# Laying the gate and up weights of 32 experts on partitions by rows 128 apart

## The edit

Gate and up of an expert are laid on the partitions by rows 128 apart: partition p holds rows p, p+128, and so on to p+896. The four rows of a half that go to one partition no longer lie side by side in memory, so a transfer of 2 MB that had 128 packets of 16 KB has 512 packets of 4 KB, one row each. The down weights keep their layout. The normed tokens are written in their natural order, without the permuting view. The router's weights (1024 rows of 128 bytes) are read by rows 128 apart as well. The gain of this norm is no longer loaded by a transfer of its own in the transposed order, but as 8 more rows of the small matrix of vectors that TensorE turns at the start.

```diff
-V_ALL = V_CONV + CONV_K * DC
+V_MOE = V_CONV + CONV_K * DC
+V_ALL = V_MOE + DC
...
-        g_moe = sb("g_moe", [P, DC])
+        g_moe = vecs[:, V_MOE:V_MOE + DC]
...
-            wg = io["w_exp_gate"][bass.ds(e, 1)].rearrange("e (p c) n -> p (e c) n", c=DC)
-            wu = io["w_exp_up"][bass.ds(e, 1)].rearrange("e (p c) n -> p (e c) n", c=DC)
+            wg = io["w_exp_gate"][bass.ds(e, 1)].rearrange("e (c p) n -> p (e c) n", c=DC)
+            wu = io["w_exp_up"][bass.ds(e, 1)].rearrange("e (c p) n -> p (e c) n", c=DC)
...
-                                 (V_BGATE, "b_gate", 2 * DC), (V_CONV, "conv_w", CONV_K * DC)):
+                                 (V_BGATE, "b_gate", 2 * DC), (V_CONV, "conv_w", CONV_K * DC),
+                                 (V_MOE, "norm_moe", DC)):
...
-            sp.dma_start(wr[:, :, :], io["router_w"].rearrange("(p c) e -> p c e", c=DC)).then_inc(s_wr, 16)
+            sp.dma_start(wr[:, :, :], io["router_w"].rearrange("(c p) e -> p c e", c=DC)).then_inc(s_wr, 16)
...
-            sp.dma_start(g_moe[:, :], io["norm_moe"].rearrange("(p c) -> p c", c=DC)).then_inc(s_wr, 16)
...
-                pe.wait_ge(s_vec, 16 * 5)
+                pe.wait_ge(s_vec, 16 * 6)
...
-            pe.wait_ge(s_wr, 48)
+            pe.wait_ge(s_wr, 32)
...
-            def norm(k, src, permuted=False):
+            def norm(k, src):
...
                 for tt in range(TT):
-                    dst, x = normed[:, tt, :], src(tt)
-                    if permuted:
-                        dst = dst.rearrange("t (c p) -> t c p", c=DC)
-                        x = x.rearrange("t (p c) -> t c p", c=DC)
-                    nc.vector.tensor_scalar(dst, x, rstd[:, tt:tt + 1], None, ALU.mult).then_inc(s_nrm, 1)
+                    nc.vector.tensor_scalar(normed[:, tt, :], src(tt), rstd[:, tt:tt + 1], None, ALU.mult).then_inc(s_nrm, 1)
...
-            norm(3, lambda tt: h[:, tt, :], permuted=True)
-            dve.wait_ge(s_wr, 48)
+            norm(3, lambda tt: h[:, tt, :])
+            dve.wait_ge(s_wr, 32)
```

## The program it belongs to

```python
u = rms_norm(h, norm_moe)                      # (256, 1024)
logits = u @ router_w + router_b               # (256, 32)
top_logit, top_idx = lax.top_k(logits, 4)
top_w = softmax(top_logit)
# for each expert e, on the tokens xblk that chose it:
gate = minimum(xblk @ w_exp_gate[e] + b_exp_gate[e], 7.0)
lin  = clip(xblk @ w_exp_up[e] + b_exp_up[e], -7.0, 7.0)
hdn  = gate * sigmoid(1.702 * gate) * (lin + 1.0)
y    = hdn @ w_exp_down[e] + b_exp_down[e]     # h += sum of top_w * y
```

## Where the time went without the edit

| what | us |
|---|---|
| time, median of 3 runs (1357.87 to 1358.22) | 1357.95 |
| the profiled execution's own time | 1361.22 |
| span of the profiled execution | 1359.3 |
| TensorE busy in the span | 1269.2 (93%) |
| VectorE busy | 373.3 (27%) |
| ScalarE busy | 289.2 (21%) |

### Its profile

How to read it: one execution, slowest core, us unless ns; L and a number is a source line. 1 busy time by engine, 2 the same in 40 slices (tenths; PEclk the granted TensorE clock), 3 DMA queues, 4 the chain that set the end, 5 groups by cost and what they waited for, 6 DMA issues and landing times.

```text
span 1359.3 us, 17441 instructions
## 1 busy us (share of the span) xinstructions
PE 1269.2 (93%) x7261; PEld 709.1 (52%) x7261; DVE 373.3 (27%) x589; ACT 289.2 (21%) x420; POOL 15.6 (1%) x30
## 2 busy tenths in 40 slices
PE   6999999999989999999999999999999899999896
PEld 5999999999945333333333333333333333333332
DVE  4445555667452111111111111111211111111111
ACT  4444545554440011000110101000001010001001
POOL 0000000010000000000000000000000000000000
PEclk9999999999997999999999999999999999999998
DMA  9654344285654999999999999999999999999993
GB/s 331 197 185 150 116 138 154 93 273 177 254 230 163 417 427 428 431 426 431 426 430 428 429 427 429 429 427 431 426 431 426 430 428 429 428 429 430 427 431 160
DMA packets 85474, 467.27 MB, mean 344 GB/s; under 512 B 4580, under 2 KB 58148, under 8 KB 60868
## 3 DMA queue, kind: packets, MB, share of 16 engines
q1 hardware_dynamic: 84980, 465.66, 84.0%
q0 software_dynamic: 320, 0.66, 0.2%
q10 hardware_dynamic: 144, 0.52, 0.1%
HBM read 465.77 MB, written 1.05 MB: 343 GB/s over the span
## 4 chain that ended last, share of the span: by engine, by line
PE 57%; DMA 36%; DVE 4%; issue 2%; ACT 1%; DVEq 0%; SPq 0%; ACTq 0%
PE ps L702 25%; PE ps L495 22%; DMA ring<-in_w_exp_up 16%; DMA ring<-in_w_exp_gate 15%; DMA slot<-in_w_exp_up 3%; DMA slot<-in_w_exp_gate 3%; PE ps L686 2%; PE ps L530 1%; PE ps L648 1%; PE ps L734 1%; DVE xg L1297 1%; DVE gates L1310 1%; PE ps L581 1%; ACT gates L969 1%; PE ps L511 1%
## 5 line engine op out<-in xcount | busy, mean ns | idle before, releaser
L702 PE MATMUL ps<-ring,xg 128*64 128x512 f32 x1536 | 348.0, 597 | 23.8 <-DMA ring<-in_w_exp_gate 18.5
L702 PEld LDWEIGHTS ps<-ring,xg 128*64 128x64 f32 x1536 | 103.2, 136 | 237.3 <-issue 181.6
L495 PE MATMUL ps<-xT_hi,cut 128*128 128x256 f32 x1024 | 187.3, 283 | 4.1 <-DVE xT_lo L1036 4.1
L702 PE MATMUL ps<-ring,gates 128*64 128x512 f32 x768 | 171.5, 595 | 11.0 <-ACT gates L969 11.0
L495 PEld LDWEIGHTS ps<-xT_hi,cut 128*128 128x128 f32 x1024 | 159.4, 190 | 4.5 <-ACT cut L826 4.5
L1044 DVE TENSOR_TENSOR cut<-ring,cut 128x1024 fp32r<-128x1024 f32 x108 | 128.0, 1228 | 73.8 <-ACT cut L826 73.6
L1232 DVE TENSOR_SCALAR bias_of<-const 128x128 fp32r<-128x128 f32 x33 | 9.5, 286 | 485.7 <-PE ps L702 485.7
L495 PE MATMUL ps<-xT_lo,cut 128*128 128x256 f32 x512 | 128.1, 282 | 0.0
L826 ACT CAST cut<-ring 128x1024 fp32r<-128x1024 f32 x108 | 107.8, 1049 | 81.9 <-PE ps L495 79.2
L702 PEld LDWEIGHTS ps<-ring,gates 128*64 128x64 f32 x768 | 53.3, 137 | 112.3 <-issue 95.7
L495 PEld LDWEIGHTS ps<-xT_lo,cut 128*128 128x128 f32 x512 | 97.4, 190 | 0.0
(11 more groups left out here) (201 smaller groups left out, 1173.9 us busy)
## 6 DMA issues: line engine op xcount, KB each, us to landing
ring<-in_w_exp_gate SPq DMA_DIRECT2D x48, 2048.0 KB, 33.0
ring<-in_w_exp_up SPq DMA_DIRECT2D x48, 2048.0 KB, 35.4
ring<-in_w_exp_down SPq DMA_DIRECT2D x48, 2048.0 KB, 34.5
ring<-in_w_in SPq DMA_DIRECT2D x30, 1024.0 KB, 5.2
qk<-in_w_exp_gate SPq DMA_DIRECT2D x8, 2048.0 KB, 32.1
slot<-in_w_exp_gate SPq DMA_DIRECT2D x8, 2048.0 KB, 34.4
qk<-in_w_exp_up SPq DMA_DIRECT2D x8, 2048.0 KB, 35.4
slot<-in_w_exp_up SPq DMA_DIRECT2D x8, 2048.0 KB, 35.4
```

What stands on the lines that cost most here:

```text
L495: last = nc.tensor.matmul(bank(b, j * T, T), s_, m_, start=(c == 0 and wp + xp == 0), stop=(c == DC - 1 and wp == 1))
L702: last = nc.tensor.matmul(bank(b)[half * SLOTS:(half + 1) * SLOTS, :], w0(part, j), rows(s)[:, j, half * 512:(half + 1) * 512], start=(row ...
```

## Measured

The edit cost 1.8% of the run time.

The kernel after takes 1382.93 us (median; 1382.73 to 1386.12) against 1358.09 us for the kernel before in the same comparison: 24.8 us more, a ratio of 1.018 (95% interval 1.0168 to 1.0193). It is slower, by a little under 2% and clear of the scatter.

A forecast was written before the change was run, and what follows sets the result against it. The prediction took DMA transfers to bound the kernel from about 436 to 1333 us. It summed +9 us for packets and -0.7 us for the norm to near +8 us, forecasting 1366 us, range 1355 to 1384 us.

The forecast's parts named there:

- the transfers bound the expert stage: From about 436 to 1333 us, DMA engines were said to be busy throughout at 429 GB/s and to bound the kernel.
- all of the lost rate is paid: Gate and up, 268 MB or 626 us, were taken as wholly on the path: 6.3 us per cent of rate lost.
- What a 4 KB packet carries: Rate for gate and up, read from loads of x and mem: 414 GB/s (23 us more) or 426 (4 us more).
- The upper reading: 426 GB/s in one microsecond of a load with 4 KB packets, 4 us more for gate and up; the prediction leaned here.
- The estimate from two packet sizes that was put at the slow end: For gate and up, from 1 KB and 16 KB packets: 8.8 ns fixed per packet, 411 GB/s at 4 KB, 27 us more.
- The norm's scaling without the permuting view: Before the routing, two scalings at 0.75 us instead of 1.12 us each: 0.7 us less.
- The router's 1,024 small packets and one more early vector load: At the kernel's start, these loads were said to add well under 1 us, as later pieces wait for TensorE anyhow.

## Looking back

### Why the prediction had the right sign and a third of the size

**The main cause.** The kernel reads 403 MB of expert weights through DMA engines that are busy throughout, and the change cuts the 268 MB of gate and up into 65,536 packets of 4 KB instead of 16,384 of 16 KB. Each further packet costs its engine 8 to 9 ns, and 3,072 further packets on each of 16 engines make the 24.8 us (1382.93 against 1358.09 us). The price is measured at 8, 4 and 2 KB, against the 16 KB of the kernel before; the added time is the ratio's excess times the time of the kernel before, except for the change itself, where the medians are subtracted:

| gate and up read as | further packets on each engine | ratio to the kernel before | us added | ns for each |
|---|---|---|---|---|
| 16 KB, rest of the change kept | 0 | 1.0002 (0.9991 to 1.0014) | 0.3 | |
| 8 KB, pieces 1 MB apart | 1,024 | 1.007 (1.0053 to 1.0086) | 9.5 | 9.3 |
| 4 KB, rows 512 KB apart (the change) | 3,072 | 1.018 (1.0168 to 1.0193) | 24.8 | 8.1 |
| 4 KB, rows 8 KB apart | 3,072 | 1.0203 (1.0186 to 1.022) | 27.6 | 9.0 |
| 2 KB, rows 512 KB apart | 7,168 | 1.0467 (1.045 to 1.0485) | 63.5 | 8.9 |

By the intervals the price is 7.0 to 11.4 ns at 8 KB, 7.4 to 9.7 ns over the two runs at 4 KB and 8.5 to 9.2 ns at 2 KB. With only the packets put back to 16 KB the whole loss is gone (first line), so nothing else in the change costs time that can be measured (the interval leaves room for 2 us).

**That the transfers bound the expert stage: right; that all of the lost rate is paid, at 6.3 us for each per cent: somewhat too dear.** The DMA share was 1.01 before and 1.02 after while the rate fell from 429 to 415 GB/s, and TensorE's waits for gate and up grew from 31.7 to 54.6 us. TensorE was busy for 284.4 of 300 us before, so it had room, but room on TensorE does not bring bytes sooner. In the 300 us from 600 us on, gate and up lost 4.9% of their rate (worked out below), which at 6.3 us for each per cent would be 31 us; 24.8 us were measured. Part of the difference is that this stretch is not the whole stage: from 436 to 480 us the kernel before moved 421 GB/s and the kernel after 417, so little was lost there, and the first seven places can be filled before the routing is known. Why the start runs otherwise was not tried. So this stretch alone makes a packet look dearer than whole runs do: 1.0 us more for an expert, over its 96 further packets on each engine, is about 10 ns.

**What a 4 KB packet carries: this step failed.** The prediction had two short readings of 4 KB packets, 414 GB/s (23 us more) and 426 GB/s (4 us more), leaned to the upper one and put the packets at 9 us, which is about 423 GB/s for gate and up. From the 415 GB/s of the stretch from 600 us, with the 4.19 MB of down taken at the 429 GB/s of before (9.8 of the 30.3 us), gate and up moved 8.39 MB in 20.5 us, 408 GB/s, and the kernel took 24.8 us more. The upper reading was one microsecond, from 275.90 us, of the load of mem, the 1 MB that the cross-attention reads in 4 KB packets. The microsecond ahead of it, and the half microseconds around both, in the kernel before (last two columns: DMA share, GB/s):

```profile
274.90:275.90 1.00, 0.61 (x5) 0.64 (x6) 0.85 (x3) 1.00 (x3) 1.00 (x3) 1.00 1.02 414
...
275.00:275.50 0.50, 0.21 (x2) 0.24 (x3) 0.50 (x2) 0.50 (x1) 0.50 (x2) 1.00 1.01 418
275.50:276.00 0.50, 0.50 (x6) 0.50 (x6) 0.35 (x2) 0.50 (x2) 0.50 (x2) 1.00 0.98 401
276.00:276.50 0.50, 0.50 (x7) 0.50 (x6) 0.50 (x1) 0.50 (x1) 0.50 (x2) 1.00 1.09 451
276.50:277.00 0.50, 0.50 (x6) 0.50 (x6) 0.50 (x1) 0.50 (x2) 0.50 (x2) 1.00 0.97 401
```

The full microsecond ahead reads 414, as the load of the tokens from 3 us on did, and the half microseconds scatter from 401 to 451 GB/s. A reading with a scatter of 50 cannot tell 411 from 429, and the share beside it (1.09 with the 451) shows that this half microsecond is credited with more than its length of packet time. The range reached up to 1384 us and so just took in the measured 1382.93 us; it did so only by the estimate at its slow end.

**The estimate from two packet sizes that was put at the slow end came nearest.** A straight line through packets of 1 KB (353 GB/s) and of 16 KB (429 GB/s) has 8.8 ns fixed for each packet and gives 411 GB/s at 4 KB and 27 us. Its points came from 10 and 300 us of transfers at a DMA share over 1. Measured were 408 GB/s and 24.8 us. Its rate is a little too high and its time 2 us too long; the second miss comes from taking all of the lost rate as paid, and part of the closeness in time is luck, as the two work against each other. The Trainium skill, "DMA: Bandwidth & Descriptors", section "Why small descriptors are slow (HBM only)", states a fixed overhead of about 3 cycles for each packet, beside 32 bytes of descriptor data for each operation, and calls joining descriptors worthwhile only up to 256 bytes. An estimate from that page's cycles (3 cycles at its 850 MHz, 3.5 ns) would be 11 us for this change. The runs disagree: 8 to 9 ns for each packet, and a loss that is clear at 8, 4 and 2 KB.

**The norm's scaling without the permuting view, put at 0.7 us less: right in size, too small to be seen in the time.** Two scalings took 1.42 us instead of 2.24 us, and the routing stood at 415.65 instead of 416.41 us. With the packets back at 16 KB and this edit kept, the time was within 0.1% of the kernel before (ratio 1.0002); the start of the expert stage lies between 414.70 and 416.63 us over the five traces that have this edit, a spread larger than the gain.

**The router's 1,024 small packets and one more early vector load, put at well under 1 us: right, nothing measurable.** They too are kept in the kernel with the packets back at 16 KB, at a ratio of 1.0002.

**Distance in memory was not the cause.** The rows that one partition takes lie 512 KB apart after the change. With rows 8 KB apart and the same number of 4 KB packets the kernel took 1386.24 us and the stage moved 416 GB/s, no faster than with 512 KB (1382.93 us, 415 GB/s). The Trainium skill, "DMA: Bandwidth & Descriptors", section "Latency and other measured facts", tells of copies between tensors in HBM that grow slower as the pitch from one partition's row to the next rises through large powers of two, from 207 GB/s at 512 KiB to 103 GB/s at 4 MiB. Neighbouring partitions here read from addresses 4 KB apart (8 KB with the 8 KB packets, 32 KB in the kernel before and with rows 8 KB apart), so no run shows that case.

**SyncE's long issues were not the cause either.** After the change single issues take several microseconds and the chain of waits puts 15% on SyncE. But the kernel before, limited to four transfers under way, took 1359.46 us (ratio 1.0004) at 429 GB/s. With 8 KB packets the queue was as deep as before (33.4 us from issue to landing against 33.0), SyncE had 0% of the chain, and 9.5 us were lost all the same; with 2 KB packets the engines were still busy throughout (share 1.04). The likely reading is that a full queue holds the issue up while the engines stay busy: SyncE then spends in the issue what it spent before waiting for a free place (802 us before, 271 us after). What exactly holds it up was not measured.

### What to carry to other kernels

In a stage that is bound by transfers, count packets as well as bytes: here each further packet cost 8 to 9 ns on its engine at 2, 4 and 8 KB, so splitting pieces of 16 KB into pieces of 4 KB cost 4.9% of those bytes' rate and 1.8% of the kernel. Keep the rows that lie together in memory on one partition and permute the small operand instead, which cost 0.8 us once. To forecast a packet size, fit a line through two saturated stretches of other sizes, 10 and 300 us long here, rather than read a microsecond at the same size.

### What was not expected of the hardware

- The price of a packet doesn't vanish at large sizes: gate and up in 8 KB packets still lose 9.5 us over 1,024 further packets on each engine, with 424 GB/s in the stage against 429.
- After the change an issue by SyncE of a transfer with 512 packets took up to 12 us well into the stage, against 0.33 us before with 128 packets. The loss at 4 KB is still the one that the packets alone give (8 to 9 ns for each, as at 8 KB and 2 KB), so no run shows a cost of the long issues:

```profile
1258.84 11.97 SPq L341 DMA_DIRECT2D qk<-in_w_exp_up  x1
1270.91 4.73 SPq L341 DMA_DIRECT2D ring<-in_w_exp_up  x1
```

- About half of the queue's depth was of no use: with the kernel before held to four transfers under way, 19.4 us instead of 32 to 35 us from issue to landing, the time stayed within 0.2% (ratio 1.0004, 0.9995 to 1.0014).
